# The first up-projection unit cut into thirds of its columns and put around the sample tokens' output product, with the PSUM banks of the later down product renamed to match

## What was changed

The first up unit, `up 0 0`, is cut by columns into three units of 16 matmuls of 384 tokens each. `upa 0` (tokens 0 to 383) stands ahead of `xs 0`; `upa 1` (384 to 767) stands behind the last `st`; what is left of `up 0 0` (768 to 1151, with the sample tokens) stays behind `sts 2`. `upa 0` waits for the two last `xn`, the rest of `up 0 0` for `xns`. The three thirds share one PSUM set, one bank each. `xs 1` no longer takes a set of its own: its 4 blocks go into the third bank of the set that `up 0 0` holds, ahead of its last third. So one set fewer is taken, every up unit uses the other set than before, and the pairs `a` and `b` of the down product swap banks to match. Orders of ACT, DVE, POOL and SP stay as they were.

```diff
-    o += [("xs", 0), ("xs", 1), ("st", 2, 14), ("st", 2, 15), ("sts", 2), ("up", 0, 0), ("rb", 2, 0), ("rb", 2, 1),
-          ("rb", 2, 2), ("up", 0, 1)]
+    o += [("upa", 0), ("xs", 0), ("xs", 1), ("st", 2, 14), ("st", 2, 15), ("upa", 1), ("sts", 2), ("up", 0, 0),
+          ("rb", 2, 0), ("rb", 2, 1), ("rb", 2, 2), ("up", 0, 1)]
...
-        elif n == "xs":
-            o.append((u, "dve", ("xsa", u[1])))
-        elif n == "up":
+        elif u == ("upa", 0):
+
+            o.append((("xs", 0), "dve", ("xsa", 0)))
+            o.append((("up", 0, 0), "dve", ("ur", 0, 0)))
+        elif n == "up" and u != ("up", 0, 0):
             o.append((u, "dve", ("ur", u[1], u[2])))
...
-        pair = {n: PS[:, b:b + 2, 0:TQ] for n, b in (("b", 4), ("c", 2), ("a", 0), ("d", 6))}
+        pair = {n: PS[:, b:b + 2, 0:TQ] for n, b in (("b", 0), ("c", 2), ("a", 4), ("d", 6))}
...
+                elif kind == "upa":
+                    t = u[1]
+                    if t == 0:
+                        a = take_set(("up", 0, 0))
+                        e.wait_ge(act_op, ACT["xn", 2, 15])
+                        e.wait_ge(dve_op, DVE["xn", 2, 14])
+                    wb = slab(("up", 0, 0))
+                    for k in range(KC):
+                        m = e.matmul(acc_of(("up", 0, 0))[:, t, 0:NW], lhsT=wb[:, k, 0:P],
+                                     rhs=X2[:, k, t * NW:(t + 1) * NW], start=(k == 0), stop=(k == KC - 1))
+                    m.then_inc(pe_unit, 1)
+                elif u == ("up", 0, 0):
+                    e.wait_ge(dve_op, DVE["xns",])
+                    wb = slab(u)
+                    for k in range(KC):
+                        m = e.matmul(acc_of(u)[:, 2, 0:NW], lhsT=wb[:, k, 0:P], rhs=X2[:, k, 2 * NW:TO],
+                                     start=(k == 0), stop=(k == KC - 1))
                     m.then_inc(pe_unit, 1)
...
-                    if (fg, j) == (0, 0):
-                        e.wait_ge(act_op, ACT["xn", 2, 15])
-                        e.wait_ge(dve_op, DVE["xns",])
...
-                    src = acc_of(("xs", u[1]))[:, :, :].rearrange("p a t -> p (a t)")[:, 0:n * P]
+                    src = acc_of(("xs", 0)).rearrange("p a t -> p (a t)") if u[1] == 0 else acc_of(("up", 0, 0))[:, 2, :]
```

More of the change, by code:

```diff
@@ L880, in _ @@
                 elif kind == "xs":
-                    a = take_set(u)
                     if u[1] == 0:
+                        a = take_set(u)
                         e.wait_ge(act_op, ACT["osc", 3])
+                    else:
+                        a = acc_of(("up", 0, 0))
                     for k in (range(12) if u[1] == 0 else range(12, KC)):
@@ L886, in _ @@
                         for c in range(4):
-                            m = e.matmul(a[:, (k % 12) // 4, (k % 4) * P:(k % 4 + 1) * P],
+                            m = e.matmul(a[:, k // 4 if u[1] == 0 else 2, (k % 4) * P:(k % 4 + 1) * P],
                                          lhsT=wb[:, c, (k % 8) * P:(k % 8 + 1) * P], rhs=O[:, c, NPR:TO],
```

## The program it belongs to

```python
h = h + cross_attn(rmsnorm(h, norm_x_g), k_mem, v_mem, w_q, w_x_out)
h = h + jnp.square(jax.nn.relu(rmsnorm(h, norm_mlp_g) @ w_up)) @ w_down

def rmsnorm(x, g):
    xf = x.astype(jnp.float32)
    r = lax.rsqrt(jnp.mean(xf * xf, axis=-1, keepdims=True) + EPS)
    return (xf * r).astype(x.dtype) * g
```

## Baseline

| | |
|---|---|
| median of 3 runs | 2256.16 us |
| profiled execution: time | 2256.04 us |
| its span on the slowest cores (3 and 6) | 2254.2 us |
| outside the span | 1.84 us |
| fastest core's span | 2246.4 us |
| PE busy | 2168.1 us, 96% of the span |
| mean granted clock of the 8 cores | 0.985 to 0.989 |

### One profiled run, no edit

One profiled execution on the slowest core, in us unless ns is written; L12 is line 12 of the kernel. 1 busy time (PEld: TensorE's weight loads), 2 busy tenths in 40 slices (PEclk: granted clock), 3 DMA queues, 4 the chain that ended last, 5 costly groups with the idle time before them and its releaser, 6 DMA issues.

```text
span 2254.2 us, 37214 instructions; the slowest of 8 cores (2246.4 to 2254.2 us)
## 1 busy us (share of the span) xinstructions
PE 2168.1 (96%) x15758; PEld 1417.6 (63%) x15758; DVE 951.9 (42%) x1065; ACT 329.5 (15%) x488; POOL 149.3 (7%) x284
## 2 busy tenths in 40 slices
PE   5999999999999999999999899999999999999994
PEld 2666666666666666556665566776677667766783
DVE  1273343222222321125436434762387227723676
ACT  2621010101001112211113311001100110011110
POOL 0000000000000010121221000000000000000000
PEclk8999999999999999999999999999999999999997
DMA  8655555454454495589999134443344333433344
GB/s 209 142 92 96 94 99 95 84 89 85 82 99 84 85 206 134 97 134 168 169 158 152 32 64 75 76 75 70 62 76 78 73 71 74 81 60 73 76 76 168
DMA packets 51281, 226.18 MB, mean 100 GB/s; under 512 B 6192, under 2 KB 8624, under 8 KB 32304
## 3 DMA queue, kind: packets, MB, share of 16 engines
q0 software_dynamic: 40320, 189.06, 49.0%
q1 hardware_dynamic: 10800, 34.75, 4.7%
HBM read 400.63 MB, written 12.20 MB: 183 GB/s over the span
## 4 chain that ended last, share of the span: by engine, by line
PE 93%; DMA 3%; DVE 2%; ACT 1%; issue 1%; DVEq 0%; SPq 0%; ACTq 0%; POOLq 0%
PE PS L610 63%; PE PS L960 19%; DMA Z<-xT 2%; PE PS L642 2%; PE PS L728 1%; PE PS L716 1%; PE PS L766 1%; PE PS L877 1%; DVE BIG L1557 1%; DMA UW<-cv 1%; PE PS L789 1%; PE PS L803 0%; PE PS L851 0%; PE PS L841 0%; ACT UW L999 0%
## 5 line engine op out<-in xcount | busy, mean ns | idle before, releaser
L610 PE MATMUL PS<-BIG,wbuf 128*128 128x384 bf16 (+1 forms) x3840 | 633.7, 326 | 1.2 <-ACT UW L1088 1.2
L610 PE MATMUL PS<-Z,wbuf 128*128 128x384 bf16 x3648 | 601.2, 327 | 0.0
L610 PEld LDWEIGHTS PS<-BIG,wbuf 128*128 128x128 bf16 x3840 | 375.1, 98 | 252.7 <-issue 1.4
L610 PEld LDWEIGHTS PS<-Z,wbuf 128*128 128x128 bf16 x3648 | 356.6, 98 | 235.5 <-issue 4.4
L960 PE MATMUL PS<-M,wbuf 128*128 128x288 bf16 x2048 | 261.5, 286 | 0.1
L610 PE MATMUL PS<-M,wbuf 128*128 128x384 bf16 x1344 | 228.5, 326 | 4.1 <-DVE BIG L1390 1.9
L960 PEld LDWEIGHTS PS<-M,wbuf 128*128 128x128 bf16 x2048 | 200.3, 98 | 51.1 <-issue 0.3
L1471 DVE SCALAR_TENSOR_TENSOR UW<-PS,rbc 128x1152 f32<-128x1152 f32 x64 | 86.9, 1357 | 324.9 <-PE PS L610 315.3
L960 PE MATMUL PS<-UW,wbuf 128*128 128x288 bf16 x1536 | 199.8, 286 | 0.0
L1137 ACT ACTIVATE M<-UW 128x1152 bf16<-128x1152 f32 x64 | 74.4, 1163 | 748.8 <-DVE UW L1471 748.8
L610 PEld LDWEIGHTS PS<-M,wbuf 128*128 128x128 bf16 x1344 | 127.3, 97 | 85.3 <-issue 6.0
(11 more groups left out here) (192 smaller groups left out, 1301.4 us busy)
## 6 DMA issues: line engine op xcount, KB each, us to landing
wbuf<-w_up POOLq DMA_DIRECT2D x32, 1024.0 KB, 8.2
wbuf<-w_down POOLq DMA_DIRECT2D x32, 1024.0 KB, 8.3
Z<-xT SPq DMA_DIRECT2D x16, 577.0 KB, 9.4
BIG<-xT SPq DMA_DIRECT2D x16, 576.0 KB, 8.0
y<-BIG SPq DMA_DIRECT2D x16, 576.0 KB, 5.8
wbuf<-w_cx POOLq DMA_DIRECT2D x8, 1024.0 KB, 9.6
wbuf<-w_v POOLq DMA_DIRECT2D x8, 1024.0 KB, 12.5
wbuf<-w_bu POOLq DMA_DIRECT2D x8, 1024.0 KB, 10.3
```

The costliest lines, as they stand in the source:

```text
L610: m = e.matmul(a[:, t, 0:w], lhsT=wb[:, k0 + k, col:col + P], rhs=src[:, k0 + k, t * NW:t * NW + w], start=(k == 0), stop=(k == nk - 1))
```

## On the chip

The kernel needs nearly the same time, 0.19% less.

The changed kernel took 2252.1 us (median of 20 runs) against 2256.31 us of the kernel before on the same chips, ratio 0.9981 with a 95% interval from 0.9974 to 0.9989. That is 4.2 us, clear of noise and far inside the 2% that counts as no change; 2252.3 us had been forecast. Runs in which the cores of one die showed a lower granted clock throughout are left out of ratios. The profiled execution took 2251.31 us, its slowest core is core 4.

What follows compares the result with a forecast made beforehand. PE, busy 96% of the span, bounds; the border costs core 3 7.05 us standing and 4.0 of half clock. Gaining 3.72 us, core 6 ends last at 2250.5; plus 1.84 outside the span, 2252.3 us, range 2250.0 to 2255.0.

Steps and rivals of the forecast that it cites:

- The first third can't use the first wait: Ahead of `xs`: `upa 0` starts only at 1260.28, 3.25 us of idle time stays, then 3.4 us at half clock.
- The rival without a first drop: At the PE wait ahead of `upa 0`: 0.46 us shorter, it leaves the clock up; 1.7 us more gained, 2250.6; chance 0.08.
- The sample chain is delayed by `upa 0`: At `xsa 0` on DVE: it begins at 1267.47, 2.16 us later than before.
- The second wait shrinks and the clock stays up behind it: Ahead of `sts` on PE: 3.3 us of waiting become 0.9, too short for the clock to fall.
- The rival in which the clock falls again: Behind the shorter wait ahead of `sts`: half clock again, `rb` some 1.7 us later, 2254.0, or up to 2256.2; chance 0.11.
- A new wait ahead of `rb`: On PE ahead of `rb`: 16 matmuls no longer hide the making of `dg`, so PE waits 0.9 to 1.0 us.
- 4.27 us on core 3 and 3.72 on core 6: At the attention and MLP border: `up 0 1` starts that much earlier; on core 3 2.33 is half clock, the rest waiting.
- The slowest core decides, and it is core 6: Over the whole span: core 6 ends last, at 2250.5 us, which with 1.84 us outside the span gives 2252.3.
- The slower rival: From `upa 0` to `rb`: three breaks in 20 us keep the clock at half, 2259.8 us; chance 0.04.
- The first third does fill the first wait: Ahead of `xs`: `upa 0` runs from 1257.03, 3.25 us more gained and 1.7 of clock, 2247.4 us; chance 0.02.
- Nothing is given back later: Behind the border: loads, DVE and ACT operations released by PE move along; no wait seen that would give the gain back.
- the prediction's remark on what can be told from no change, 45 us: On the whole run: 2%, 45 us, is about what a measurement can tell from no change; 0.98 for within 2%.

Runs made afterwards that it cites:

- the second execution of the change: The changed kernel run again, nothing edited, against the kernel before: ratio 0.9979, mean border time 20.15 us.
- the run with work thrown away: Kernel before with sets and banks renamed, `up 0 0` uncut, plus 16 matmuls ahead of `sts` whose result is overwritten: ratio 0.9991 to the kernel before.
- the two kernels without a long wait: Kernel before with `osc 3` early on ACT and `up 0 0` cut: 32 matmuls ahead of `sts`, ratio 0.9951; or 24 ahead, 24 behind, ratio 0.9944.

## Afterwards

### Why the prediction was right

- *The first third can't use the first wait.* Right: PE waits 3.35 us (3.25 forecast) for `xn 2 15`; the handing over took 0.36 us, not 0.26. The half clock behind it was forecast as 3.4 us; it was that on four cores, 6.8 on three, none on one. The mean, 4.3, is a little worse than the forecast. On the three cores it cost 2.5 to 2.8 us (half of the busy time in it), more than the 2.33 given as the upper bound. The rival without a first drop thus came true on one core of eight, and in the second execution of the change on none.
- *The sample chain is delayed by `upa 0`.* Right in its direction, 2.16 us forecast: 2.02 on core 4, 0.6 on core 3, which had no half clock, and up to 3.3 on the cores with the longer one.
- *The second wait shrinks and the clock stays up behind it.* Right: 0.72 us (0.9 forecast), and 1.00 behind it on all 8 cores in both executions. The rival in which the clock falls again did not occur. But one of the two reasons given against it held by luck: that the clock stays up over 2 us of standing still is so for the pause of core 3 that the earlier trace rows show. In the same trace core 6 has 3.4 us of half clock behind the same pause (last section). What shows that the shorter waits leave the clock up are the runs: none of 80 was followed by half clock.
- *A new wait ahead of `rb`.* Right: 0.90 us (0.9 to 1.0 forecast). The table load took 1.28 us and the root followed within 0.02 us, as in the earlier trace rows. The Trainium skill (ScalarE: Activation LUTs, What ACT_TABLE_LOAD costs) has 1.38 us of drain on top; no run here shows it on this chain, with or without cover.
- *4.27 us on core 3 and 3.72 on core 6.* The mean of 8 cores was 3.95. I split the gain of core 3 into 2.33 of clock and 1.9 of waiting; measured are 1.9 and 2.1, and the run with work thrown away gives 2.0 for the clock alone.
- *The slowest core decides, and it is core 6.* The size held, 2249.6 us against 2250.5, but not the core: core 4 was last. Which core is last, and how long its half clock lasts, changes from one execution to the next, so that step was worth no more than the mean.
- *The slower rival*, half clock from `upa 0` to `rb`: not seen on any core. (In its sum, 1286.4 is the end of `rb`, not its start.) The Trainium skill's account (TensorE: Matmul & The Clock Gate, A second HAM failure mode: psum-queue depth-cycling) is of micro-idles that come frequently, between one group of matmuls and the next; this border has one or two brief waits, so the prediction stretched it, and no run here tries it. Of 80 waits of about 1 us or less at the border (0.41 to 1.01 us; seven profiled executions, 8 cores each) none was followed by half clock before the next long wait.
- *The first third does fill the first wait*, the rival: it did not occur, and its price was too high. `xs` waits for the copy `osc 3` too, so it could not start before 1260.74 in any case; that is 2.16 us ahead of the 1262.90 of the forecast, not 3.25, and with the 1.7 of the clock 2248.4 us instead of 2247.4.
- *Nothing is given back later.* Right: the border's 3.95 us and the run's 4.2 us agree within the interval, and the rest of the span is as long as before.

The mechanism of the forecast held, term by term: its steps give a border of 1278.40 - 1258.89 = 19.51 us, and the cores with the forecast 3.4 us of half clock have 19.43 to 19.70. That the median fell within 0.2 us of 2252.3 is partly luck: core 4 set the time instead of core 6, the half clock was longer on three cores and absent on one, and the interval of the ratio alone is 3.4 us wide. The same interval shows that the prediction's remark on what can be told from no change, 45 us, was far too coarse.

The name of the change, thirds put around the output product, would have pointed to the wrong half: the third placed ahead of the product is the part that doesn't pay.

### What to carry to other kernels

Before filling a wait with work, look at what the waiting instruction is queued behind: here one copy moved past two operations of its own queue gained as much as cutting a unit in three. Work that fills a wait must have its inputs near the wait's beginning, or it only delays the chain that it was to hide: here they came when 3.35 of its 3.71 us were over. A wait of 3.2 us or more on the matmul engine cost its own length here and nearly always half clock behind it, so price both, and spread the filling work so that each wait behind it gets its share. A behaviour of the clock that one core shows once is no rule: look at all cores before a forecast rests on it.

### What the runs showed of the hardware that was not expected

The first wait at the border repeats to 0.02 us from core to core and from run to run (3.71 where `xs` waits for the copy, 3.35 where `upa 0` waits for `xn`), the long second one to 0.1 us (3.24 to 3.34). The half clock behind them does not. At 88 waits of 3.2 to 3.7 us (all profiled executions, 8 cores each) the clock fell during or behind the wait in 87 cases, for 3.4 us of time or for 6.8, on different cores in different executions, and once not at all: core 3 in the profiled execution of the change, whose PE had waited 3.35 us like the rest (windows of that core over the wait and behind it).

```profile
1250.20:1253.40 3.20, 0.00 (x0) 1.00 0.00 0
1253.40:1259.00 5.60, 5.56 (x69) 1.00 0.01 3
1259.00:1270.00 11.00, 9.31 (x85) 1.00 0.53 96
```

It makes the border time of one kernel differ by up to 2.7 us between cores (18.02 to 20.72), while the two kernels without a long wait have 14.71 to 14.82 and 13.48 on every core.

Shorter pauses are followed by half clock less often, and not never. The pause of the earlier trace rows, 2.0 us ahead of L699, stands in every profiled execution on every core, and a stretch of 3.4 us at half clock begins in it or within 1.6 us behind it in 18 of 80 cases; at a pause of about 2.0 us later on, ahead of L789, it is 3 of 80. One of the 18 is core 6 of the kernel before (timeline, then windows):

```profile
103.80 0.34 PE L699 MATMUL PS<-ones_b,UW 128*128 128x1 bf16 x8 [2.03 <-ACT UW L1081]
```
```profile
101.80:103.80 2.00, 0.00 (x0) 1.00 0.00 0
103.80:104.50 0.70, 0.70 (x13) 0.99 0.00 0
104.50:107.90 3.40, 3.40 (x19) 0.50 0.02 5
```

Of the 80 short waits at the border none was followed by half clock, and of some 850 pauses of 0.6 to 1.7 us elsewhere (60 to 2195 us into the span, all profiled executions) one was. What decides in each case, and between the lengths of the half clock, was not tried.
